# VectorE's order around three branch products: norm and rotation of the heads first, gated copy second

**Profile.** How to read it: one execution, slowest core, us unless ns; L and a number is a source line. 1 busy time by engine, 2 the same in 40 slices (tenths; PEclk the granted TensorE clock), 3 DMA queues, 4 the chain that set the end, 5 groups by cost and what they waited for, 6 DMA issues and landing times.

```text
span 2020.9 us, 22905 instructions
## 1 busy us (share of the span) xinstructions
PE 1874.7 (93%) x8579; PEld 1512.7 (75%) x8579; DVE 1473.4 (73%) x1128; ACT 1193.3 (59%) x1072; POOL 143.8 (7%) x177
## 2 busy tenths in 40 slices
PE   6999988789998898878799999999999999999996
PEld 4877676668887676656688888888888888888885
DVE  4776767554546855555588888988889888888885
ACT  5546556344435354443476777767777677776773
POOL 2340010200002500100000000000000000000000
PEclk9999999889999999979699999999999999999998
DMA  9556666435554464435199999999999999999993
GB/s 314 179 173 208 232 237 208 136 128 185 178 176 140 154 210 156 136 117 172 46 348 342 358 364 349 349 342 357 361 352 346 342 360 361 345 355 342 359 358 142
DMA packets 227624, 521.31 MB, mean 258 GB/s; under 512 B 8820, under 2 KB 15368, under 8 KB 227568
## 3 DMA queue, kind: packets, MB, share of 16 engines
q1 hardware_dynamic: 224640, 513.70, 73.0%
q0 software_dynamic: 2672, 6.72, 1.3%
q10 hardware_dynamic: 256, 0.13, 0.0%
HBM read 518.26 MB, written 2.26 MB: 258 GB/s over the span
## 4 chain that ended last, share of the span: by engine, by line
PE 79%; DVE 12%; ACT 4%; issue 2%; POOL 1%; DMA 1%; SPq 0%; DVEq 0%; ACTq 0%; POOLq 0%
PE B L1653 17%; PE B L1655 17%; PE B L1654 17%; PE X L1653 5%; PE X L1655 5%; PE X L1654 5%; DVE lo L1083 4%; DVE conv L1240 2%; PE B L2045 2%; ACT hi L671 2%; PE B L1723 2%; PE B L1724 1%; PE X L1695 1%; PE X L2088 1%; DVE yacc L1587 1%
## 5 line engine op out<-in xcount | busy, mean ns | idle before, releaser
L1083 DVE TENSOR_TENSOR lo<-raw,hi 128x2048 fp32r<-128x2048 f32 x491 | 1112.2, 2283 | 263.6 <-ACT hi L671 261.3
L671 ACT CAST hi<-raw 128x2048 fp32r<-128x2048 f32 x491 | 932.7, 1904 | 509.8 <-PE B L1655 382.7
L1653 PE MATMUL B<-hi,xg_hi 128*128 128x512 f32 x896 | 358.7, 400 | 7.4 <-DVE lo L1083 6.6
L1655 PE MATMUL B<-hi,xg_lo 128*128 128x512 f32 x896 | 350.2, 391 | 0.0
L1654 PE MATMUL B<-lo,xg_hi 128*128 128x512 f32 x896 | 350.1, 391 | 0.0
L1653 PE MATMUL B<-hi,hT_hi 128*128 128x512 f32 (+2 forms) x704 | 277.0, 393 | 16.3 <-DVE lo L1083 12.8
L1654 PE MATMUL B<-lo,hT_hi 128*128 128x512 f32 (+2 forms) x704 | 271.0, 385 | 0.0
L1655 PE MATMUL B<-hi,hT_lo 128*128 128x512 f32 (+2 forms) x704 | 270.6, 384 | 0.0
L1653 PEld LDWEIGHTS B<-hi,xg_hi 128*128 128x128 f32 x896 | 168.6, 188 | 54.9 <-DVE lo L1083 22.4
L1655 PEld LDWEIGHTS B<-hi,xg_lo 128*128 128x128 f32 x896 | 168.6, 188 | 36.1
L1654 PEld LDWEIGHTS B<-lo,xg_hi 128*128 128x128 f32 x896 | 168.9, 189 | 32.6
(11 more groups left out here) (319 smaller groups left out, 1742.8 us busy)
## 6 DMA issues: line engine op xcount, KB each, us to landing
raw<-in_moe_w SPq DMA_DIRECT2D x336, 1024.0 KB, 5.2
raw<-in_ada_w SPq DMA_DIRECT2D x48, 1024.0 KB, 5.2
raw<-in_w_in SPq DMA_DIRECT2D x48, 1024.0 KB, 5.1
raw<-in_ffn_w SPq DMA_DIRECT2D x33, 1024.0 KB, 5.1
raw<-in_w_out SPq DMA_DIRECT2D x8, 1024.0 KB, 5.0
raw<-in_a_w_o SPq DMA_DIRECT2D x4, 1024.0 KB, 5.0
raw<-in_w_in SPq DMA_DIRECT2D x4, 832.0 KB, 4.7
raw<-in_w_in SPq DMA_DIRECT2D x4, 512.0 KB, 6.9
```

The source lines that it names most:

```text
L671: act.copy(hi[:, h, 0:n], raw[:, s, 0:n]).then_inc(S["hi_ready"], 1)
L1083: dve.tensor_tensor(lo[:, s, 0:n], raw[:, s, 0:n], hi[:, h, 0:n].bitcast(F32), ALU.subtract).then_inc(S["lo_ready"], 1)
L1653: pe.matmul(out, s_hi, w_hi, start=start, stop=False)
L1655: return pe.matmul(out, s_lo, w_hi, start=False, stop=stop)
```

**Timings so far.**

- median of 3 runs: 2023.84 us (2023.51 to 2024.33)
- the profiled execution: 2022.77 us, span 2020.9 us
- TensorE (PE) busy: 1874.7 us, 93% of the span
- VectorE (DVE) busy: 1473.4 us, 73%
- ScalarE (ACT) busy: 1193.3 us, 59%
- GpSimd (POOL) busy: 143.8 us, 7%
- mean granted TensorE clock: 0.962

**Reference program.**

```python
qa = rms_norm(a_q.reshape(b, t, 2 * A_HEADS, A_QK_DIM), lp['a_q_norm'])
ka = rms_norm(a_k.reshape(b, t, 2 * A_HEADS, A_QK_DIM), lp['a_k_norm'])
qb = rms_norm((rms_norm(b_q, lp['b_q_lora_norm']) @ lp['b_w_uq']).reshape(b, t, B_HEADS, B_QK_DIM), lp['b_q_norm'])
kb, vb = mla_expand(rms_norm(b_kv, lp['b_kv_lora_norm']), b_kpe, lp)   # its keys are normed per head
if latent:            # the second group of tokens
    qa, ka = axial_rope(qa, rows), axial_rope(ka, rows)
    qb, kb = rope_tail(qb, rows), rope_tail(kb, rows)
...
gates = jax.nn.sigmoid(gate_logits.reshape(b, t, N_BRANCH, D_MODEL))
merged = (gates[..., 0, :] * out_a + gates[..., 1, :] * out_b
          + gates[..., 2, :] * out_c + gates[..., 3, :] * out_d)
y = merged @ lp['w_out']
```

**Patch.** On TensorE and ScalarE the order of instructions stays as it was: `branch_product` moves from just ahead of `fill(...)` into `fill(...)`. On VectorE, `fill("b_up0")`, `fill("b_up1")` and `fill("a_n0")` stand behind the norm and rotation, so there the whole of `branch_product` (the lo tiles of the units that it runs first, the gated copies, the additions) now comes after the norm and rotation of the heads. The counts of `br_lo` that TensorE awaits ahead of the products of branches 2 and 3 are given by a table.

```diff
+PRODUCT_AT = [{"b_up0": 2, "b_up1": 3, "a_n0": 1}, {"b_up0": 2, "b_up1": 3, "a_n0": 1}]
+BR_LO = {3: 2, 2: 4, 1: 6, 0: 8}
...
                 def fill(step):                       # on ScalarE, VectorE and TensorE
+                    if step in PRODUCT_AT[l]:
+                        branch_product(PRODUCT_AT[l][step])
                     run(units.take(FILL[step][l]))
...
@@ ScalarE @@
-                    branch_product(2 if g == 0 else 3)
                     fill(f"b_up{g}")
...
-                        branch_product(1)
                     fill(f"a_n{g}")
...
@@ TensorE @@
-                    pe.wait_ge(S["br_lo"], 8 * l + 2 * BR_ORDER.index(b) + 2)
+                    pe.wait_ge(S["br_lo"], 8 * l + BR_LO[b])
...
                     ins.then_inc(S["b_up"], 1)
-                    branch_product(2 if g == 0 else 3)
                     fill(f"b_up{g}")
...
-                    if g == 0:
-                        branch_product(1)
                     fill(f"a_n{g}")
```

**Forecast.** TensorE was taken to bound the mixer stages, standing where VectorE is late. Losses of 2.5 + 2.3 + 1 + 1.4 = 7.2 us gave 2031 us, 8 times in 10 between 2026 and 2037.

**After the run.** Slower: a run takes 0.58% more time than it did.

The changed kernel takes 2036.33 us (median of 12 runs, 2028.01 to 2038.10), the one before 2023.62 us (median of 12, 2021.85 to 2024.93). The ratio is 1.0058, 95% interval 1.0049 to 1.0066: 11.7 us slower (9.9 to 13.4). The profiled execution took 2036.62 us, its span is 2034.7 us against 2020.9 us.

What follows compares the result with a forecast made beforehand.

Steps and rivals of the forecast that it cites:

- the first layer's first product: Copies wait for power and norm, to 157.4 against a product ended at 155.1: 2.3 us lost.
- nothing moves on TensorE: In the mixers TensorE's order stays, only VectorE's changes around three products per layer; it matters where TensorE waits for VectorE.
- the second layer's second product: TensorE stands 5 us for a bank free at about 796.6 and no longer waits 2.4 us for the heads: 2.5 net.
- the second layer's first product: Branch C's product in the second layer: 0 us lost.
- the first layer's second product: Nine unit tiles ahead: 5 us lost at its start as their lo tiles wait, 4 won back, 1 us net.
- the third products: Branch B's products: estimated 1.4 us lost in the second layer, 0 in the first.
- the clock: A clock drop behind a 5 us pause could add 2 to 3 us; slack could take as much.
- VectorE's idle time: Rival B of the experiments: the loss is VectorE's idle time ahead of the norm, 15.9 us over six products; no chance given.
- The other side: Heads' results come early, waits of 2.4 and 4.6 us vanish, bank waits hidden: 2018 us; faster by over 0.2%: 0.06.

**Why the prediction was right in direction and mechanism, and short in size.**

**Main cause.** (Each layer has three such products, of branches C, D and B in that order; a lo tile is the low part of a weight tile, which TensorE needs for its passes.) VectorE now waits for GpSimd's power (2.1 to 3.2 us) and does the heads' norm and rotation (1.9 to 4.1 us) ahead of the lo tiles and the gated copies for which TensorE comes next. TensorE stands: 2.3 us behind the first layer's first product, 4.7 us at the late lo tiles ahead of the second, 4.8 us and 3.1 us for banks behind the second layer's second and third. The waits of 4.6 and 2.4 us that the change takes away are smaller. In the mixers TensorE is idle 9.4 us longer and, at a lower granted clock, busy 3.9 us longer, 13.3 us of the 13.8 by which the spans differ. With the lo tiles alone put back ahead of the norm the kernel took 2022.3 us, ratio 0.9996 to the kernel before against 1.0058; in its trace TensorE's idle time in the mixers is 7.1 us shorter than in the changed kernel, and 6.0 us more come from matmuls at full clock that were at half clock there.

**Right: nothing moves on TensorE, so only its waits for VectorE count.** The change was argued from what TensorE needs next, not from VectorE's work, which stays the same (1473.4 us busy before, 1472.8 after).

**Right: the second layer's second product, forecast 2.5 us lost.** The stand is 4.8 us (forecast 5), the 2.4 us wait for the heads is gone, and the stretch is 2.0 us longer.

**Right: the second layer's first product costs nothing.** Four unit tiles stand between sum of squares and product; the stretch is 61.11 us before and 61.12 us after. VectorE's 2.1 us of idle time is hidden there.

**Short: the first layer's first product, forecast 2.3 us.** The stand is that (2.3 us), but the stretch is 4.2 us longer: 1.6 us came about 30 us later, where 190.2 to 193.6 us ran at half clock and the kernel before did not. The stand is not shown to be the cause: when TensorE was given useless matmuls through it, the same stretch still ran at half clock. With this product alone behind the norm the kernel lost 4.0 us (1.0020).

**Short: the first layer's second product, forecast 1 us (5 lost, 4 won back).** The stand at its start is 4.7 us, but it is followed by ten microseconds at half clock; 6.7 us are won back behind the product (TensorE is 13.4 us later than in the kernel before ahead of it and 6.7 us late afterwards). Net 2.4 us. With the second products alone behind the norm the stand was the same 4.7 us, less ran at half clock (about 3 us instead of 10), and the stretch was no longer than before (56.65 us against 57.00). The second products of both layers alone cost 6.1 us (1.0030) where the forecast's terms make 3.5; its trace, of a run at 2026.7 us, has 3.7 in the mixers.

**Unclear: the third products, forecast 0 and 1.4 us.** In the changed kernel's trace they are 0.5 and 4.3 us, with a stand of 3.1 us for the bank and half clock behind it in the second layer. The forecast's 1.4 had no working behind it. With the third products alone behind the norm the times show no loss (ratio 0.9999, 0.9989 to 1.0008), but the six quick runs of ten had a mean granted clock of 0.966 or 0.967 against 0.962 for the kernel before. The trace of that kernel has the stand (3.2 us) and a last stretch 3.9 us longer than before. So in that run the loss is there. In the quick ones, which have no trace, the higher clock is the likely reason that it does not show; why they had it is open.

**The step that was mis-sized: the clock.** The forecast left it outside its sum, as 2 to 3 us that slack might take back. In the changed kernel's trace more of TensorE's matmuls in the mixers run at half clock, and they take 3.9 us longer; nothing took that back. The trace's mixers are 13.3 us longer where the sum had 7.2 (the times themselves give 11.7): of the 6.1 us between, 3.9 are the clock, and 2.2 are stands (9.4 us of added idle time against 7.2). A second measure agrees: with useless matmuls put into TensorE's stands, in both kernels, the six stretches differ by 10.0 us instead of 13.3. The times themselves are no measure of it. The changed kernel filled took 2027.2 us (ratio 1.0022), the one before filled 2024.1 us (0.9994), which differ by only 5.7 us (3 to 8.5). But the filled changed kernel ran at a mean granted clock of 0.969 against 0.961 for its partner, and 7.0 of the 11.0 us by which its trace is shorter than that of the unfilled one lie where nothing was filled. The Trainium skill, "TensorE: Matmul & The Clock Gate", section "HAM oscillation — how this bites in real kernels", describes work that starts at half clock behind each of a kernel's waits for DMA. For the stands of 3.1, 4.7 and 4.8 us the trace agrees (matmuls 0.43 us apart behind the 4.8 us stand, 0.23 us before it); behind the 2.3 us stand the matmuls ran at full clock.

**Refuted: that VectorE's idle time is the loss by itself.** With only the wait for the power moved ahead of the products, and the norm left behind, VectorE idles the same 15.9 us, and the kernel lost 6.5 us (1.0032). The moments at which TensorE needs the results had given 1 to 4 us. In its trace the mixers are 7.7 us longer: 4.3 us of stands, near that, and 3.4 us of matmuls that took longer at half clock.

**Slips in the sums.** The other side was put at 2018 us if both old waits (2.4 and 4.6 us) vanish at no cost; 2023.8 less 7.0 is 2016.8 us. The first product's copy was put at 157.4 us, where its terms (152.05, 2, 2 and 1.2) make 157.25, and a stand of 5 us less 2.4 is 2.6 and not 2.5. None of this moves the forecast by more than 0.2 us.

**What to carry to other kernels.**

When one engine serves a busier one, order its work by when the busier one comes for each result: here work for a later step (the norm of the heads, needed behind the next unit tiles) went ahead of work that was needed at once (lo tiles, a copy that frees a bank). Work that must first await a third engine belongs behind the work that does not: behind the lo tiles of the second products the power was ready and the norm ran without a pause, and a kernel with that order was level with the one before. And cost a stand of TensorE of several microseconds at more than its length, for the matmuls behind it may run at half clock: here 3 to 4 us on top of 9.4. Filling a stand with useless matmuls is no clean way to price this, for it also changed the clock far behind the stand.

**What the runs showed of the hardware.**

The time of one kernel moves in steps, and they go with the mean granted clock of the run. The one with the third products alone behind the norm ran six times at 2021.1 to 2022.4 us (clock 0.966 or 0.967) and four times at 2026.1 to 2028.3 (0.960 to 0.964); the one with the lo tiles ahead of the norm five times at 2017.4 to 2020.5 (0.967 to 0.969) and five times at 2024.2 to 2030.3 (0.961 to 0.964). The kernel before took 2021.7 to 2023.7 us at 0.962 and 2025.4 to 2027.5 at 0.958 or 0.959. A line through the runs of each kernel gives about 1.1 us for 0.001 of clock. By this estimate, at the 0.962 of the kernel before, the changed kernel is 12 us slower than it, the one with the lo tiles put back 4 us and not level, and the one with the third products alone behind the norm 5 us and not level, and the two kernels with filled stands are 9 us apart and not 5.7.

The granted clock is at one of its two levels, and which matmuls a half-clock stretch covers differs from run to run and from kernel to kernel, also far behind the change: 241 to 247.7 us was at 0.50 in the kernel before and 241 to 247 us at 1.00 in the changed kernel with its stands filled. A difference of 4 us between two kernels therefore needs several timed runs of each, with the granted clock of each run beside its time. A single trace can show a loss, as for the third products, that the median does not.
